# Moving DRAM-to-DRAM copies and loads of a trunk layer away from the turns between passes, with longer landing times in its planner

### What does this kernel compute?

```python
def trunk_layer(x, p, c0, n0, m0, buf_k, buf_v):
    x = x + 0.5 * swiglu(rms_norm(x, n1), wg1, wu1, wd1)       # D 1024, D_FF 2816
    h = rms_norm(x, nm)
    q_m, k_m, v_m, o_m, i_m, f_m, q_a, k_a, v_a = split(h @ w_in)
    y_m, state = mlstm_mixer(q_m, k_m, v_m, o_m, i_m, f_m, ...)  # 4 heads x 128, chunks of 128 rows
    y_a = swa_banded(q_a, k_a, v_a, sinks)                       # window 128, or the sample's cache
    x = x + concat([y_m, y_a]) @ w_out
    return x + 0.5 * swiglu(rms_norm(x, n2), wg2, wu2, wd2)
# samples: new_k, new_v = cache[:, 1:] with the new row appended; the mLSTM state C, n, m is updated
```

### What was edited?

Four edits. The ten `xcp` copies get a planned place and a wait in the middle of pass 2 (one per weight tile from tile 6 on) in place of the one behind each `ml`. The two cache copies get a step of their own, `kvold`, after tile 9 of pass 5. In the planner, `ml` 2 to 7 come behind `xl` 15, `ml` 10 behind `xl` 21, and `xl` 16 and 17 behind `ml` 7. Planned landing times grow, without a change to the transfers.

```diff
-                    q >= XFIRST and ('SP', ('mst', q - 11)), XFIRST <= q < XLAST and ('SP', ('xcp', 9)), lands=7.0)
+                    q >= XFIRST and ('SP', ('mst', q - 11)), XFIRST <= q < XLAST and ('SP', ('xcp', 9)), q in (16, 17) and ('SP', ('ml', 7)), lands=8.0 if XFIRST <= q < XLAST else 14.0)
...
-                put('POOL', ('wgu', p, j), 1.2, *before(UNIT['wgu', p, j]), lands=6.0)
+                put('POOL', ('wgu', p, j), 1.2, *before(UNIT['wgu', p, j]), lands=9.0)
...
-                put('POOL', ('wd', p, gi, k), 1.2, *before(UNIT['wd', p, gi, k]), lands=6.0)
+                put('POOL', ('wd', p, gi, k), 1.2, *before(UNIT['wd', p, gi, k]), lands=9.0)
...
-                    put('SP', ('xst', p, i), 0.1, ('DVE', ('dn', p, 3, i, 0)), ('DVE', ('dn', p, 3, i, 1)), lands=8.0)
+                    put('SP', ('xst', p, i), 0.1, ('DVE', ('dn', p, 3, i, 0)), ('DVE', ('dn', p, 3, i, 1)), lands=10.0)
...
+        behind = ('SP', ('xl', 15)) if 2 <= c < 8 else ('SP', ('xl', 21)) if c == 10 else None
...
-        m(mq(c), 'ml', 1.3 if full else 0.1, ('SP', ('xst', *place(c))), c >= 2 and c < FULL + 2 and dve('hn', c - 2), *last_u, c >= FULL + 3 and ('SP', ('mst', c - 3)), c > FULL and dve('hn', c - 1), lands=7.0)
-        if c < 10:
-            put('SP', ('xcp', c), 0.1, ('SP', ('ml', c)), lands=12.0)
+        m(mq(c), 'ml', 1.3 if full else 0.1, ('SP', ('xst', *place(c))), c >= 2 and c < FULL + 2 and dve('hn', c - 2), *last_u, c >= FULL + 3 and ('SP', ('mst', c - 3)), c > FULL and dve('hn', c - 1), behind, lands=12.0 if full else 15.0)
...
-        m('SP', 'mst', 0.1, dve('wo', c, 0), dve('wo', c, 1), lands=3.0)
+        m('SP', 'mst', 0.1, dve('wo', c, 0), dve('wo', c, 1), lands=4.0)
...
-            SP(6.0, ('s_cin', bt), *((dve('s_qkb'), dve('s_nns'), sp('s_stat')) if bt < 2 else (sp('s_cout', bt - 2),)))
+            SP(8.0, ('s_cin', bt), *((dve('s_qkb'), dve('s_nns'), sp('s_stat')) if bt < 2 else (sp('s_cout', bt - 2),)))
...
-            SP(5.0, ('s_kl', h), *((sp('s_cout', 6), sp('s_cout', 7)) if h == 0 else (pe('s_KT', 1),)))
+            SP(10.0, ('s_kl', h), *((sp('s_cout', 6), sp('s_cout', 7)) if h == 0 else (pe('s_KT', 1),)))
...
-            SP(5.0, ('s_vl', h), dve('s_Vd', 0) if h else pe('s_KT', 3))
+            SP(10.0, ('s_vl', h), dve('s_Vd', 0) if h else pe('s_KT', 3))
...
-            SP(5.0, ('stage', k), act('fold', k - 3) if k > 10 else act('s_yTs'), dve('s_yTm'), sp('s_kv'))
+            SP(15.0, ('stage', k), act('fold', k - 3) if k > 10 else act('s_yTs'), dve('s_yTm'), sp('s_kv'))
...
+    for k in range(10):
+        put('SP', ('xcp', k), 0.1, ('PE', ('u', 2, 6 + k, 0, 1 if k < 4 else 2)), lands=12.0)
+    put('SP', ('kvold',), 0.1, ('PE', ('u', 5, 9, 0, 1)), lands=20.0)
...
-                if p == 5:
-                    e.dma_start(out=sk_d[:, 0:127, :], in_=cK_d[:, 1:128, :]).then_inc(d_kvold.sem, 16)
-                    e.dma_start(out=sv_d[:, 0:127, :], in_=cV_d[:, 1:128, :]).then_inc(d_kvold.sem, 16)
+            elif k == 'kvold':
+                e.wait_ge(*pe.at('u', 5, 9, 0))
+                e.dma_start(out=sk_d[:, 0:127, :], in_=cK_d[:, 1:128, :]).then_inc(d_kvold.sem, 16)
+                e.dma_start(out=sv_d[:, 0:127, :], in_=cV_d[:, 1:128, :]).then_inc(d_kvold.sem, 16)
             elif k == 'xcp':
                 j = it[1]
+                e.wait_ge(*pe.at('u', 2, 6 + j, 0))
                 e.dma_start(out=x2_d[j * 128:(j + 1) * 128, :], in_=xin_d[22 + j]).then_inc(d_xcp.sem, 16)
```

### Where does the old version spend its time?

One profiled execution on the slowest core, in us unless ns is written; L12 is line 12 of the kernel. 1 busy time (PEld: TensorE's weight loads), 2 busy tenths in 40 slices (PEclk: granted clock), 3 DMA queues, 4 the chain that ended last, 5 costly groups with the idle time before them and its releaser, 6 DMA issues.

```text
span 2039.6 us, 44753 instructions; the slowest of 8 cores (2014.4 to 2039.6 us)
## 1 busy us (share of the span) xinstructions
PE 1878.3 (92%) x12829; PEld 1086.8 (53%) x12829; DVE 1272.4 (62%) x3217; ACT 1065.1 (52%) x2323; POOL 173.1 (8%) x270
## 2 busy tenths in 40 slices
PE   3899988999989999999999998699998989999998
PEld 2456544443335555555555655456655555655554
DVE  2423336788965677874587786387774667765444
ACT  5621146342244766655656756466655665654333
POOL 1000000000001000111110101000001000001110
PEclk9999998999999999999999999799999999999999
DMA  9764478445459823437543527634456353357554
GB/s 221 189 129 73 73 185 209 74 76 124 104 114 235 179 43 73 95 74 146 123 85 73 115 61 153 145 65 98 95 96 151 66 105 84 76 122 146 86 97 119
DMA packets 90642, 233.35 MB, mean 114 GB/s; under 512 B 8660, under 2 KB 30472, under 8 KB 89192
## 3 DMA queue, kind: packets, MB, share of 16 engines
q0 software_dynamic: 48048, 137.56, 39.4%
q1 hardware_dynamic: 42360, 92.93, 14.7%
HBM read 313.41 MB, written 45.65 MB: 176 GB/s over the span
## 4 chain that ended last, share of the span: by engine, by line
PE 68%; DMA 13%; DVE 8%; ACT 6%; issue 5%; DVEq 0%; SPq 0%; ACTq 0%; POOL 0%; POOLq 0%
PE ps L984 17%; PE ps L967 15%; PE ps L974 15%; PE ps L936 7%; PE ps L1166 3%; DMA sb_xr<-xin 3%; PE ps L942 2%; DMA sb_mix<-win 1%; DMA x<-sb_xm 1%; DMA sb_xm<-y 1%; PE ps L1052 1%; DVE sb_sg L1584 1%; DMA sb_mix<-wout 1%; PE ps L1140 1%; DMA sb_wout<-sC 1%
## 5 line engine op out<-in xcount | busy, mean ns | idle before, releaser
L967 PE MATMUL ps<-sb_hT,sb_ring 128*128 128x320 bf16 (+5 forms) x2640 | 477.0, 325 | 28.3 <-ACT sb_hT L1307 11.1
L974 PE MATMUL ps<-sb_hT,sb_ring 128*128 128x320 bf16 (+5 forms) x2640 | 476.2, 324 | 21.4 <-ACT sb_hT L1307 14.6
L984 PE MATMUL ps<-sb_ring,sb_actb 128*128 128x512 bf16 (+1 forms) x1980 | 455.1, 382 | 19.2 <-ACT sb_mix L1359 8.5
L967 PEld LDWEIGHTS ps<-sb_hT,sb_ring 128*128 128x128 bf16 x2640 | 252.9, 99 | 186.4 <-issue 40.3
L974 PEld LDWEIGHTS ps<-sb_hT,sb_ring 128*128 128x128 bf16 x2640 | 253.9, 99 | 177.9 <-issue 34.8
L984 PEld LDWEIGHTS ps<-sb_ring,sb_actb 128*128 128x128 bf16 (+1 forms) x1980 | 186.7, 98 | 240.4 <-issue 35.9
L1318 ACT ACTIVATE sb_sg<-ps 128x320 f32<-128x320 f32 (+3 forms) x264 | 127.1, 481 | 345.7 <-PE ps L967 295.8
L1628 DVE SCALAR_TENSOR_TENSOR sb_xr<-ps,sb_xr 128x512 f32<-128x512 f32 x344 | 229.8, 687 | 89.6 <-PE ps L984 87.4
L1584 DVE TENSOR_TENSOR sb_actb<-sb_sg,ps 128x320 bf16<-128x320 f32 (+5 forms) x330 | 176.9, 537 | 163.6 <-PE ps L974 120.7
L936 PE MATMUL ps<-sb_win,sb_mix 128*128 128x512 bf16 (+1 forms) x1024 | 225.4, 368 | 5.3 <-ACT sb_mix L1411 3.8
L1584 DVE TENSOR_TENSOR sb_sg<-sb_sg,ps 128x320 f32<-128x320 f32 (+3 forms) x264 | 142.2, 540 | 133.1 <-ACT sb_sg L1322 125.1
(11 more groups left out here) (280 smaller groups left out, 2085.1 us busy)
## 6 DMA issues: line engine op xcount, KB each, us to landing
sb_ring<-wgu POOLq DMA_DIRECT2D x110, 512.0 KB, 8.5
sb_ring<-wd POOLq DMA_DIRECT2D x55, 512.0 KB, 7.6
sb_ring<-wgux POOLq DMA_DIRECT2D x44, 512.0 KB, 6.9
y<-sb_xr SPq DMA_DIRECT2D x43, 512.0 KB, 3.3
sb_mix<-win SPq DMA_DIRECT2D x8, 1426.0 KB, 14.8
sb_xr<-xin SPq DMA_DIRECT2D x22, 512.0 KB, 17.3
sb_ring<-wdx POOLq DMA_DIRECT2D x22, 512.0 KB, 7.0
x<-sb_xm SPq DMA_DIRECT2D x14, 512.0 KB, 3.4
```

The lines of the kernel that those rows point to most:

```text
L967: m = e.matmul(ps[:, 0:w], wgu(p, j)[:, 0, dc, :], hTv(p)[:, dc, t0:t0 + w], start=dc == 0, stop=dc == 7)
L974: m = e.matmul(ps[:, 0:w], wgu(p, j)[:, 1, dc, :], hTv(p)[:, dc, t0:t0 + w], start=dc == 0, stop=dc == 7)
L984: m = e.matmul(ps[0:nt, :], actv[:, jl, i * 128:i * 128 + nt], wd(p, gi, jl)[:, half * 512:(half + 1) * 512], start=jl == 0, stop=jl == nj ...
```

### How fast was the old version?

| | |
|---|---|
| median of 3 runs | 2037.94 us (2036.25 to 2208.47) |
| profiled execution | 2041.16 us |
| span of its slowest core (core 1) | 2039.6 us |
| TensorE busy | 1878.3 us (92%) |
| VectorE / ScalarE busy | 1272.4 / 1065.1 us |
| mean granted clock, core 1 | 0.974 |
| chain that ended last | PE 68%, DMA 13%, DVE 8%, ACT 6%, issue 5% |
| longest single wait of TensorE | 17.8 us, for `sb_hn` from VectorE (L1604) |

### What did the forecast say?

TensorE, busy for 92% of the span, was the bound, with gain only from idle stretches and lost clock at two transfer-bound turns: two thirds of 42.4 us (about 28) plus 4 us, so 2038 - 32 = 2006 us, range 1988 to 2030 us.

### Did it help?

Run time went down by 2.9%.

The kernel after takes 1978.01 us (median of 4 runs, 1975.49 to 1978.91), against 2037.94 us. The ratio is 0.9708, with a 95% interval of 0.9685 to 0.9731: about 59 us less (the two runs of before that count took 2036.25 and 2037.94 us). Runs with one die or both at a lower clock, such as those of before at 2108 and 2208 us, are left out of this ratio and of all that follow.

What follows compares the result with a forecast made beforehand.

Steps and rivals of the forecast that it cites:

- The cache copies: Turn into pass 5: mixer store takes 24.4 us behind both copies; 22.9 us idle and clock, two thirds counted as gain.
- The turn from pass 0 to 1: Two transfer-bound 25 us stretches: 6.6 + 6.6 us idle and 6.3 us of clock, 19.5 us together, two thirds counted.
- The landing times: Longer planned landings let other work precede steps waiting for the sample caches and output weights: 4 us gain.
- The clock: Lower granted clock at two turns costs 6.3 us (pass 0 to 1) and 3.9 + 3.2 us (into pass 5).
- The other side: New order everywhere, late mixer loads in pass 1 and moved copies in mid-pass cost 35 us, giving 2041 us.

Runs made afterwards that it cites:

- The sample's part: Kernel before with only the planned landing of the sample's state and cache loads and of the output weights raised (8, 10, 10, 15 us): 0.9972 (0.9925 to 1.0018).

### Why was the prediction right in its direction and wrong in its size?

The main cause of the measured 59 us (2037.94 to 1978.01 us, ratio 0.9708) is the longer planned landing times. Alone they took the kernel of before to 0.9857 (2005.88 us, about 29 us), and on top of all moved transfers they gave the step from 0.988 to 0.9708, about 35 us. All moved transfers together, with the old landing times, gave 0.988, about 24 us. Most of that is the move of the two cache copies, with 0.9904 alone, about 19 us.

- **Direction.** The forecast was 2006 us, faster by 32 us, with 0.27 on faster by over 2%. It became faster by 2.9%, outside the range of 1988 to 2030 us.
- **The cache copies** were charged with a stalled turn, two thirds of whose 22.9 us of idle time and lost clock the forecast took as gain, about 15 us. With only these copies moved and the order on the compute engines untouched, the stretch around that turn fell by 14.6 us and the kernel took 2019.1 us. The mechanism and the size held; the text had named the turn wrongly (it is that from pass 3 to 4).
- **The turn from pass 0 to 1**, with the input copies taken out and mixer loads put behind the row loads, was to give two thirds of 19.5 us, about 13 us. The turn did fill: with all transfers moved and the old landing times TensorE was busy for 88.71 of 90 us, where it had been 74.08 us. The stretch up to the first store of pass 1 shrank by only 1.0 us, with a lower clock (0.96) and a wait of 6.7 us for the sample's cache later in it, and the next stretch by 10.3 us, so in the median over the cores most of the 13 us came, one pass later. By the slowest core these moves gave only some 5 us beyond the cache copies. In the order of the kernel after, the input copies are worth more: with only them back behind their mixer loads it took 1990 and 1994 us, 12 us or more over 1978 us. The forecast took all eight row loads there for those of pass 1; two are of pass 2.
- **The landing times** are the step that failed. They were put down for 4 us, as help for the sample's caches and the output weights, and brought 29 us alone and 35 us on top of the moves: the term was too small by a factor of seven or more, and this made the forecast miss. The forecast looked for gain in two turns, which hold 29 of the 161 us in which TensorE was idle, and held that in mid-pass TensorE hardly waits; yet from 575 to 600 us, away from both turns, it was busy for 15.44 of 25 us. The sample's part brought 0.28%, about 6 us, near the forecast, but its interval of 0.9925 to 1.0018 takes in no gain at all. Not counted at all were weights and rows: raising only the planned landing of the weight tiles from 6 to 9 us gave 0.9912, and of row loads, mixer loads and stores alone 0.9905. Before, TensorE's fixed order held steps whose data came late, such as 9.81 us for weights planned at 6 and 14.00 us for a gather of mixer rows planned at 7. With later planned landings other matmuls come first: with the rows' landing times alone, TensorE did 499 matmuls in the 68 us of the turn from pass 4 to 5, in place of 413, though no transfer was moved by hand. The same numbers also changed the order in which transfers are issued, and no run parts that from TensorE's order.
- **The clock.** The forecast added the clock lost in two turns to their idle time. The two did go together: the 25 us from 575 us had 15.44 us of TensorE work at a granted clock of 0.86 before, and 23.71 us at 1.00 with the longer landing times alone. Over the span TensorE was busy for 15.7 us less at the same 12829 matmuls, while the mean granted clock of the slowest core's profile rose from 0.974 to 0.988; that the 15.7 us are clock is an inference. The Trainium skill, "TensorE: Matmul & The Clock Gate", section "Part 1: The HAM clock gate", describes a clock that is throttled by default and released by activity, at 1.2 or 2.4 GHz; the clock of 0.86 beside waits and of 1.00 without them agrees.
- **The other side**, that late mixer loads and the moved copies hold back mid-pass work, did not show. The two cache copies land in 7.8 and 10.5 us in mid-pass, the ten input copies in 5.5 us in the median, and no stretch of the kernel after is longer than before, but for 2.6 us ahead of the first store, where cores of one kernel differ by up to 10 us.

What stays open: the parts do not add up exactly (19, 29 and 5 us against 59 us), how much of the landing times' gain comes through TensorE's order and how much through that of the transfers is not shown, and which single landing value matters most within rows, mixer loads and stores was not tried.

### What carries over to other kernels?

Where a program's order comes from a planner, compare its planned transfer times with the measured ones early: a landing planned at 6 or 7 us that takes 10 to 14 us at the busy places puts waiting steps ahead of ready ones on an engine that works in a fixed order. Plan with the times of the crowded stretches and not with those of quiet ones, and measure each stretch afterwards: here this gained 29 us in all, yet with the rows' values alone one stretch became 9.2 us longer. Keep large DRAM-to-DRAM copies off the turns, and judge a freed turn by the next milestones after it, not by the turn itself.

### What did the runs show of the hardware that was not expected?

The same two copies of 1016 KB took 16.0 and 21.1 us at a turn and 7.8 and 10.5 us in mid-pass, about half. A 512 KB mixer store behind them took 24.4 us at the turn and 11.2 us there once they were moved; the median of such stores in the kernel after is 2.7 us. The ten input copies of 512 KB took 16.4 us in the median before and 5.5 us after. And a DMA share near full does not say by itself that TensorE waits: the stretch from 300 to 325 us had 0.95 before with TensorE busy for 18.40 us, and 0.99 after with 24.99 us.
